# First block of a two-layer recurrent decoder step: setup, carried convolution state, first norm and first projection merged; mean squares from token rows

**Profile.** One profiled execution on the slowest core, in us unless ns is written; L12 is line 12 of the kernel. 1 busy time (PEld: TensorE's weight loads), 2 busy tenths in 40 slices (PEclk: granted clock), 3 DMA queues, 4 the chain that ended last, 5 costly groups with the idle time before them and its releaser, 6 DMA issues. The chain is left out here.

```text
span 3328.2 us, 35350 instructions
## 1 busy us (share of the span) xinstructions
PE 2948.6 (89%) x13465; PEld 1682.1 (51%) x13465; DVE 992.7 (30%) x2132; ACT 495.9 (15%) x868; POOL 89.3 (3%) x148
## 2 busy tenths in 40 slices
PE   6999998979995999999978869987996996979995
PEld 4676766633332677676752254445445443533333
DVE  1202131021112232210045564446456443221113
ACT  2012110021111111001021121121112110021113
POOL 0000000000000000000000000000000000000000
PEclk9999968989996999999988779987997998989997
DMA  3333415189995533343319918955991995388994
GB/s 120 111 117 103 152 44 191 27 322 370 351 384 218 185 116 99 97 137 117 123 44 404 413 66 328 405 199 187 402 382 50 368 408 210 136 317 353 375 389 148
DMA packets 287073, 745.95 MB, mean 224 GB/s; under 512 B 45440, under 2 KB 89052, under 8 KB 277700
## 3 DMA queue, kind: packets, MB, share of 16 engines
q1 hardware_dynamic: 273756, 673.85, 54.7%
q0 software_dynamic: 8960, 65.02, 4.9%
q10 hardware_dynamic: 4224, 5.24, 0.4%
HBM read 673.04 MB, written 196.82 MB: 261 GB/s over the span
## 5 line engine op out<-in xcount | busy, mean ns | idle before, releaser
L2406 DVE SCALAR_TENSOR_TENSOR ring<-ring,small,psum 128x512 f32<-128x512 f32 x512 | 355.7, 744 | 409.5 <-PE psum L2340 408.7
L1127 PE MATMUL psum<-x_norm,ring 128*128 128x320 f32 x1280 | 350.3, 436 | 4.0 <-DVE x_norm L286 4.0
L1127 PEld LDWEIGHTS psum<-x_norm,ring 128*128 128x128 f32 x1280 | 245.3, 192 | 107.9 <-issue 8.4
L1755 PE MATMUL psum<-x_norm,ring 128*128 128x320 f32 x1024 | 279.2, 435 | 6.1 <-DMA ring<-in_l_w_up 6.1
L353 PE MATMUL psum<-x_norm,ring 128*128 128x320 f32 x1024 | 278.7, 436 | 4.0 <-DVE x_norm L286 4.0
L1755 PEld LDWEIGHTS psum<-x_norm,ring 128*128 128x128 f32 x1024 | 195.5, 191 | 88.4 <-DMA ring<-in_l_w_up 6.6
L353 PEld LDWEIGHTS psum<-x_norm,ring 128*128 128x128 f32 x1024 | 196.2, 192 | 86.5 <-issue 6.4
L353 PE MATMUL psum<-arena,ring 128*128 128x320 f32 x768 | 210.3, 437 | 14.7 <-DMA ring<-in_l_w_down 8.4
L2340 PE MATMUL psum<-ring 72*128 72x512 bf16 x512 | 182.1, 406 | 31.7 <-DVE ring L2406 22.5
L2329 PE MATMUL psum<-ring,x_norm 128*32 128x256 f32 x2048 | 173.2, 412 | 29.3 <-DMA ring<-in_state_mlstm_C 28.7
L686 PE MATMUL psum<-ring,x_norm 128*64 128x512 f32 x896 | 197.0, 595 | 0.0
(11 more groups left out here) (418 smaller groups left out, 2785.0 us busy)
## 6 DMA issues: line engine op xcount, KB each, us to landing
ring<-in_state_mlstm_C SPq DMA_DIRECT2D x256, 512.0 KB, 8.0
out_s_m_C<-ring SPq DMA_DIRECT2D x256, 512.0 KB, 6.8
ring<-in_l_w_up SPq DMA_DIRECT2D x64, 1024.0 KB, 5.2
ring<-in_moe_w_gate SPq DMA_DIRECT2D x112, 512.0 KB
ring<-in_moe_w_up SPq DMA_DIRECT2D x112, 512.0 KB
arena<-in_moe_w_down SPq DMA_DIRECT2D x112, 512.0 KB
arena<-in_moe_w_gate SPq DMA_DIRECT2D x96, 512.0 KB
arena<-in_moe_w_up SPq DMA_DIRECT2D x96, 512.0 KB
```

What stands on the lines that cost most here:

```text
L1127: mm = pe.matmul(m.psum[:, t, 0:T], slots[:, s, k, t * P:(t + 1) * P], m.XN[:, KPS * s + k, :], start=(s == 0 and k == 0), stop=(s == SLOT ...
L1755: mm = pe.matmul(m.psum[:, t, 0:T], slots[:, s, k, t * P:(t + 1) * P], m.XN[:, KPS * s + k, :], start=(s == 0 and k == 0), stop=(s == SLOT ...
L2406: dve.scalar_tensor_tensor(part_c, part_c, wcol[:, h, bass.ds(b, 1)], m.psum[:, 5 + e, :], ALU.mult, ALU.add).then_inc(updated, 1)
```

**Old kernel.**

| what | value |
|---|---|
| time, median of 3 runs | 3326.33 us (3321.7 to 3330.8) |
| span of the profiled execution, its first to its last instruction | 3328.2 us |
| mean granted TensorE clock over the span | 0.919 |
| TensorE busy over the span | 2948.6 us (89%) |
| VectorE, ScalarE, GpSimd busy | 992.7, 495.9, 89.3 us |

**Reference program.**

```python
def rmsnorm(x, g):
    xf = x.astype(jnp.float32)
    y = xf * lax.rsqrt(jnp.mean(xf * xf, axis=-1, keepdims=True) + EPS)
    return (y * g.astype(jnp.float32)).astype(x.dtype)

def rglru_gla_mixer(xn, lru_buf, lru_h, gla_S, w_in, lru_conv_w, lru_conv_b, ...):
    proj = xn @ w_in
    xa, ga, q, k, v, g, alr = jnp.split(proj, SPLIT0, axis=-1)
    xc, new_buf = causal_conv(xa, lru_buf, lru_conv_w, lru_conv_b)
...
    x = x + mixer(rmsnorm(x)); x = x + hier_moe(rmsnorm(x))      # each of two layers
```

**Change tried.**

`setup` and `Conv.begin` for the first layer go; their loads, transposes and copies move into the block of `first_projection`. The DMA queue of SyncE now issues the three tiles of x, one tile of parameters, the first four weight slots, the other parameters, the convolution state and the rest in this order; ScalarE's own queue issues the tile of parameters that holds the norm gains. ScalarE squares each token tile as it lands (128 x 2048, with a running sum per token), VectorE and ScalarE make the reciprocal root of three columns, and TensorE spreads them over the partitions by three matmuls with the identity. TensorE turns the chunks of x through three PSUM banks; the later parameters are turned after chunk 8 and the state after chunk 15. VectorE norms each chunk when ScalarE has copied it. `constants` and `route_tables` hold the instructions that GpSimd and VectorE had in `setup`, and `add_state` those that VectorE had in `Conv.begin`. The later layer still calls `Conv.begin`, and all later norms are as before.

```diff
-def setup(nc, m, I):
...
+def constants(m, pool, consts):
+    pool.memset(m.ones[:, :], 1.0)
+    pool.memset(m.causal32[:, :], 1.0)
+    pool.drain()
+    pool.affine_select(m.ident[:, :], m.ones[:, :], [[1, P]], ALU.is_equal, 0.0, base=0, channel_multiplier=-1)
+    pool.affine_select(m.causal[:, :], m.ones[:, :], [[1, P]], ALU.is_ge, 0.0, base=0, channel_multiplier=-1)
...
+def route_tables(m, dve):
+    count = m.route[:, 2 * NE:2 * NE + OVER]
+    dve.tensor_tensor_scan(count, m.ones[:, 0:OVER], m.ones[:, 0:OVER], 0.0, ALU.mult, ALU.add)
...
+    def load_state(self, sp, state, rows, state_in):
+        sp.dma_start(rows[0:24, :], state.rearrange("a b r d -> (a b r) d")).then_inc(state_in, 16)
+
+    def turn_state(self, pe, rows, bank, turned):
+        half = min(self.chunks, 16)
+        for c in range(self.chunks):
+            mm = pe.transpose(self.m.psum[:, bank + c // half, (c % half) * 24:(c % half) * 24 + 24],
+                              rows[0:24, c * P:(c + 1) * P], self.m.ident[0:24, 0:24])
+        mm.then_inc(turned, 1)
+
+    def spread_bias(self, dve):
+        n = self.chunks
+        dve.tensor_copy(self.xout[:, :, T_P:T],
+                        self.m.prm[:, self.b:self.b + n].unsqueeze(2).to_broadcast([P, n, B * T_S]))
+        dve.drain()
+
+    def add_state(self, dve, bank, tmp):
...
-    conv.begin(nc, I["state_lru_conv"], view(m.arena, 18200, W_LRU), view(m.ring, 0, LC, B, 3))
+    x_tok = view(m.arena, 0, 3, D)
+    prow = view(m.arena, 3 * D, len(PARAM_TILES), P)
+    state_rows = view(m.arena, 18460, W_LRU)
+    squares = [view(m.xn, 0, D), view(m.xn, D, D), view(m.spare, 0, D)]
+    rstd = view(m.arena, 21120, T)
+    rstd_tok = view(m.small, 1040, 3)
+    PRM_BANK = (0, 1, 3, 0, 2)
...
-        norm = Norm(m, ctx, "norm_mix_g", 0, m.XN)
...
+        def load_params(engine, i):
+            at = 0
+            for name, k in PARAM_TILES[i]:
+                src = I[name]
+                letters = " ".join("abcd"[:len(src.shape)])
+                src = src.rearrange(f"{letters} -> ({letters})") if len(src.shape) > 1 else src
+                engine.dma_start(prow[at:at + k, i, :], src.rearrange("(k p) -> k p", p=P)).then_inc(prm_in[i], 16)
+                at += k
 
         @block.gpsimd
         def _(pool):
+            pool.memset(rstd_tok, 0.0)
+            constants(m, pool, consts)
             pool.memset(wa, 0.0)
             pool.memset(wx, 0.0)
             pool.drain().then_inc(blank, 1)
@@ -1084,8 +1072,15 @@
             def load(i, s):
                 sp.dma_start(slots[:, s, :, :], w_p[:, s, :, i * 512:(i + 1) * 512]).then_inc(landed[s], 16)
 
+            for j in range(2):
+                sp.dma_start(x_tok[:, j, :], I["x_prompt"][0, j * P:(j + 1) * P, :]).then_inc(x_in[j], 16)
+            sp.dma_start(x_tok[0:64, 2, :], I["x_sample"].rearrange("b t d -> (b t) d")).then_inc(x_in[2], 16)
+            load_params(sp, 1)
             for s in range(SLOTS):
                 load(0, s)
+            for i in range(2, len(PARAM_TILES)):
+                load_params(sp, i)
+            conv.load_state(sp, I["state_lru_conv"], state_rows, conv_in)
             sp.dma_start(wt, I["l0_w_in"][0][:, IN0C * P:IN0].rearrange("(k p) n -> p k n", p=P)).then_inc(tail_in, 16)
             sp.dma_start(wa2[0:RANK, :], I["l0_gla_wa2"].rearrange("a r n -> (a r) n")).then_inc(w2_in, 16)
             sp.wait_ge(blank, 1)
@@ -1120,7 +1115,7 @@
                     pe.wait_ge(landed[s], 16 * i + 16)
                     for k in range(KPS):
                         if i == 0:
-                            pe.wait_ge(norm.normed, KPS * s + k + 1)
+                            pe.wait_ge(normed, KPS * s + k + 1)
                         for t in range(TPB):
                             if i and s == 0 and k == 0:
                                 pe.wait_ge(w_kept, TPB * (i - 1) + t + 1)
@@ -1135,8 +1130,40 @@
                 for c in chunks:
                     pe.matmul(m.psum[:, 4 + c % 4, 0:T], w[:, c, :], xc[:, c, :], start=True, stop=True).then_inc(prod, 1)
 
-            norm.tensor(pe)
+            def turn_params(i):
+                k = sum(n for _, n in PARAM_TILES[i])
+                pe.wait_ge(prm_in[i], 16 * len(PARAM_TILES[i]))
+                pe.transpose(m.psum[:, PRM_BANK[i], 0:k], prow[0:k, i, :],
+                             m.ident[0:k, 0:k]).then_inc(prm_turned, 1)
+
+            pe.wait_ge(consts, 1)
+            for c in range(DC):
+                if c >= 3:
+                    pe.wait_ge(x_kept, c - 2)
+                for j, (t0, n) in enumerate(TILES):
+                    if c == 0:
+                        pe.wait_ge(x_in[j], 16)
+                    last = pe.transpose(m.psum[:, 4 + c % 3, t0:t0 + n], x_tok[0:n, j, c * P:(c + 1) * P],
+                                        m.ident[0:n, 0:n])
+                last.then_inc(x_turned, 1)
+                if c == 0:
+                    turn_params(0)
+                if c == 2:
+                    pe.wait_ge(inverted, 1)
+                    for j, (t0, n) in enumerate(TILES):
+                        mm = pe.matmul(m.psum[:, 2, t0:t0 + n], rstd_tok[0:n, j:j + 1].to_broadcast([n, P]),
+                                       m.ident[0:n, 0:n], start=True, stop=True)
+                    mm.then_inc(spread, 1)
+                if c == 8:
+                    pe.wait_ge(prm_kept, 1)
+                    pe.wait_ge(normed, 1)
+                    for i in range(1, len(PARAM_TILES)):
+                        turn_params(i)
+            pe.wait_ge(conv_in, 16)
+            conv.turn_state(pe, state_rows, 7, conv_turned)
+            pe.wait_ge(prm_kept, len(PARAM_TILES))
             group(0)
+            pe.wait_ge(x_kept, DC)
             group(1)
             pe.wait_ge(tail_in, 16)
             for k in range(DC):
@@ -1186,11 +1213,30 @@
                     act.activation(dst[:, c, :], m.psum[:, 4 + c % 4, 0:T], ACT.Sigmoid,
                                    bias=param(m, ("l0_lru_ba", "l0_lru_bx")[q], c)).then_inc(expd, 1)
 
+            def keep_params(i):
+                k = sum(n for _, n in PARAM_TILES[i])
+                act.wait_ge(prm_turned, i + 1)
+                act.copy(m.prm[:, i * P:i * P + k], m.psum[:, PRM_BANK[i], 0:k]).then_inc(prm_kept, 1)
+
+            load_params(act, 0)
+            act.wait_ge(consts, 1)
+            for j, (t0, n) in enumerate(TILES):
+                act.wait_ge(x_in[j], 16)
+                act.activation(squares[j][0:n, :], x_tok[0:n, j, :], ACT.Square,
+                               accum_out=rstd_tok[0:n, j:j + 1]).then_inc(squared, 1)
+            keep_params(0)
+            act.wait_ge(var, 1)
+            act.activation(rstd_tok, rstd_tok, ACT.Sqrt).then_inc(root, 1)
+            for c in range(DC):
+                act.wait_ge(x_turned, c + 1)
+                act.copy(m.x[:, c, :], m.psum[:, 4 + c % 3, 0:T]).then_inc(x_kept, 1)
+                if c == 8:
+                    for i in range(1, len(PARAM_TILES)):
+                        keep_params(i)
             act.wait_ge(negs, 1)
             act.activation(tl, tl, ACT.Exp, scale=-1.0).then_inc(expd, 1)
             act.drain()
             act.activation(tl, tl, ACT.Ln, bias=1.0).then_inc(expd, 1)
-            norm.scalar(act)
             keep(0)
             keep(1)
             act.wait_ge(tail_done, 1)
@@ -1233,9 +1279,27 @@
 
         @block.vector
         def _(dve):
+            dve.wait_ge(consts, 1)
+            route_tables(m, dve)
+            dve.wait_ge(squared, 3)
+            dve.tensor_scalar(rstd_tok, rstd_tok, 1.0 / D, EPS, ALU.mult, ALU.add).then_inc(var, 1)
+            dve.wait_ge(root, 1)
+            dve.reciprocal(rstd_tok, rstd_tok)
+            dve.drain().then_inc(inverted, 1)
+            dve.wait_ge(spread, 1)
+            dve.tensor_copy(rstd, m.psum[:, 2, 0:T])
+            dve.wait_ge(prm_kept, 1)
+            dve.drain()
+            for c in range(DC):
+                dve.wait_ge(x_kept, c + 1)
+                dve.scalar_tensor_tensor(m.XN[:, c, :], m.x[:, c, :], param(m, "norm_mix_g", c), rstd,
+                                         ALU.mult, ALU.mult).then_inc(normed, 1)
+            dve.wait_ge(prm_kept, len(PARAM_TILES))
             dve.scalar_tensor_tensor(tl, lam, -1.0, lam, ALU.mult, ALU.max)
             dve.drain().then_inc(negs, 1)
-            norm.vector(dve)
+            conv.spread_bias(dve)
+            dve.wait_ge(conv_turned, 1)
+            conv.add_state(dve, 7, view(m.ring, 0, LC, B, 3))
             dve.wait_ge(expd, 2)
             dve.tensor_scalar(c8, lam, -1.0, 0.0, ALU.mult, ALU.max)
             dve.drain()
...
-        setup(nc, m, I)
```

More of the change, by code:

```diff
@@ new lines, in constants @@
+def constants(m, pool, consts):
[4 more added lines that the diff above has]
+    pool.affine_select(m.causal[:, :], m.ones[:, :], [[1, P]], ALU.is_ge, 0.0, base=0, channel_multiplier=-1)
+    pool.drain()
```

(72 more changed lines are left out.)

**Effect.** Change in run time: -0.51%.

| | kernel before | kernel after |
|---|---|---|
| median at first | 3327.05 us (4 runs, 3321.7 to 3330.8) | 3311.39 us (4 runs, 3303.92 to 3312.82) |
| ratio, 95% interval | | 0.9949 [0.9935, 0.9963] |
| median in two later series | 3327.94 us (22 runs) and 3326.58 us (9 runs) | 3305.64 us and 3306.18 us (5 runs each) |
| their ratios, 95% intervals | | 0.9937 [0.9924, 0.9951] and 0.9941 [0.9927, 0.9954] |
| span of the profiled execution | 3328.2 us | 3302.2 us |

The change is faster, by about half a per cent. The size came out as 15.7 us at first and as 22.3 and 20.4 us in the two later series. All 14 runs of the changed kernel together have a median of 3306.6 us and reach from 3303.92 to 3315.84 us; the execution profiled in the first series is the fastest of them, so the 26 us between the two profiled spans show the upper end of the saving.

What follows compares the result with a forecast made beforehand. TensorE's first weight matmul was taken to bound the kernel: root 15, transposes 12, late parameters 1.3, state 1.05 and wait 1.5 put it at 31 us, 25 us ahead of 56.34, giving 3301 us, between 3291 and 3311.

Steps and rivals of the forecast that it cites:

- What bounds the stretch: Input projection: TensorE runs almost without gaps once its weight matmuls start, at 56.34 us, so moving that start sets the gain.
- The sum for the start, 31 us: Ahead of the first weight matmul: root spread, 13 chunk transposes, late parameters, state and a wait put its start at 31 us.
- the root spread at 15 us: Norm of x: last rows land at about 9.5 us, sums stand at about 12, root, reciprocal and spread at about 15.
- the allowance of 1.5 us: Mid-transpose wait for late parameters, which queue behind 4.2 MB of weights and land at about 21 us: 1.5 us.
- That the first group might stay at the lower clock: First 64 weight matmuls: all at 1.2 GHz would take 35 us more, giving 3336 us; slower overall had chance 0.02.
- Nothing in the later code takes it back, 25 us: Behind the first group: groups keep their order and all else moves with them, so the whole 25 us is kept.
- the estimate from the 320-wide and 8-wide rows: ScalarE's square of a 128x2048 token tile, estimated from narrower ScalarE rows at about 1.9 us.

**Why the prediction was right about the start and too high about the gain.**

The measured outcome has one main cause: the first weight matmul started at 32.2 us instead of 56.3 us, and the end followed it to within a few microseconds. Two variants bear this out. With the old blocks and only the new mean squares it started 12.8 us earlier than before and the kernel took 13.2 us less; with the merged block held back by idle waiting until 57.1 us the whole gain was gone (3332.75 us against 3327.94 us before).

**What bounds the stretch: right.** The prediction said that TensorE, once it has begun on the weights, runs without gaps. In the projection it was busy for 369.3 of 370.1 us before and 368.1 of 368.9 us after.

**The sum for the start, 31 us: right to 1.2 us, but with two misses that covered each other.** It had the root spread at 15 us, let the transposes of chunks 3 to 15 follow it, and allowed 1.5 us of waiting for the late parameters, which were to land at about 21 us. The root was spread at 15.1 to 16.9 us, because the last rows of x landed only at 11.1 us and not at 9.5; and the last parameters landed at 24.6 us. TensorE came to them so late that it waited no more than 1.2 us; with this wait their four transposes took 2.5 us, where 1.3 and 1.5 us had been summed. In the variant with the merged block and the old norm, which has no root to wait for there, it waited 3.9 us for them (3.48 and 0.39), they landed at 24.9 us, and the transposes ended no sooner. So the chain that sets the start is 24.6 us, 7 chunks (6.4 us) and the state (1.05 us): with a root on time the allowance of 1.5 us would have been too small, and that the sum came out is in part luck. The late parameters queue behind 4.2 MB of weights, as was said, and their issue was held up too: the issue of the 32 KB of one parameter took 3.62 us on SyncE, right behind the four weight slots. Whether this delayed their landing no run shows.

```profile
5.07 4.71 SPq L1073 DMA_DIRECT2D ring<-in_l_w_in  x4
...
9.82 3.62 SPq L1059 DMA_DIRECT2D arena<-in_state_lru_h  x1
```

(the queue of SyncE in the timeline of the changed kernel: start, duration of the issue.) The Trainium skill, DMA: Bandwidth & Descriptors, section on queues, rings and completion order, states that each DMA engine consumes descriptors in ring order; the trace agrees: the last of the four weight slots landed at 23.0 us, and the small loads issued behind it at 23.4, 23.7 and 24.6 us.

**Both halves of the change are needed: not said in the prediction.** New mean squares alone moved the start by 12.8 us and left a wait of 8.1 us for weights; the merged block with the old norm moved it by 5.3 us and left 16.9 us of norm behind the transposes. Together they moved it by 24.2 us, 6 us more than the two alone.

**That the first group might stay at the lower clock: rightly held unlikely.** The prediction priced the whole group at the lower level at 35 us more. By the start times in the two traces, the first 8 of its 64 matmuls (two instructions each) took 6.85 us before and 7.35 us after, the next 8 took 4.31 us in both. So the slow beginning cost 2.5 and 3.0 us, not 35. In the changed kernel the weight loads show the change of level, from one in 0.53 us to one in 0.27 us:

```profile
37.14 0.34 PEld L1122 LDWEIGHTS psum<-x_norm,ring 128*128 128x128 f32 x1 [0.20 <-issue]
37.67 0.34 PEld L1122 LDWEIGHTS psum<-x_norm,ring 128*128 128x128 f32 x1 [0.20 <-issue]
38.18 36.80 PEld L1122 LDWEIGHTS psum<-x_norm,ring 128*128 128x128 f32 x137 [0.17 <-issue]
```

(the changed kernel's timeline from 0 to 75 us: start, duration, count.) The record of the granted clock has the rise to the upper level at 38.1 us there and at 61.3 us in the kernel before, 6.0 and 5.0 us behind the first matmul of the group. The Trainium skill, TensorE: Matmul & The Clock Gate, Part 1, states that the lower rate is the default and that activity releases it, with a point of change that varies from run to run; the two traces agree with their 6.0 and 5.0 us.

**"Nothing in the later code takes it back, 25 us": the step that was mis-sized.** The gain of 25 us is right for the pair of profiled executions (26 us) but not for the medians, which gave 15.7 us at first and 22.3 and 20.4 us in two more series. The 15.7 us are in part the draw: three of the first four runs took 3310 us or more, and three of the ten later ones. The prediction took the 2902 us behind the projection as fixed. They are not: the same changed program spent 2901.1, 2901.6 and 2911.5 us there in three traced executions, with the same 12017 matmuls, and in the longest one TensorE was busy 12.6 us longer and idle 1.9 us less than in the shortest, at the lower clock for 559 instead of 523 us. In one stage of 150 matmuls a granted clock of 0.74 instead of 0.84 made 40.1 us out of 35.9 us, while the other engines did their work in the same time. No wait was found that is new in the changed kernel and large enough: over eight traces of six kernels TensorE's idle time behind the projection lay between 345.6 and 351.0 us, and two more blocks in the program did not make it faster (3307.7 us against 3306.2 us beside it).

**Open.** Each kernel with the merged block lies a little above what its start explains: the median of the changed kernel's 14 runs (3306.6 us) by about 3 us, the held-back kernel by 4 us, the merged block with the old norm by 3 us (it gained 2.4 us for 5.3 us of start). The old blocks with the new mean squares do not (13.2 us for 12.8 us), but that interval is 8 to 17 us. So a small loss that comes with the merged block is a rival to mere spread, and it is neither shown nor ruled out. That time at the lower clock goes with the longer stretch is shown for the traced executions; that the merged kernels have more of it is not. Over all runs whose clock is on record the mean granted clock of the whole span was 0.9195 in the kernel before (31 runs), 0.9191 in the changed one (14) and 0.9205 in the held-back one (11). These are too close to settle it, the more so as the kernel before had some 10 us at the lower level ahead of the last stretch in its trace, which alone take 0.0015 off its mean.

**What to carry to other kernels.**

Find the first instruction behind which the bottleneck engine never waits again, and price a change at the front by what it moves that instruction; 12.8 us of start gave 13.2 us of time here. Look for small loads that are queued behind a large one: 144 KB of parameters, queued here behind 4 MB of weights and waited for in the middle of the transposes, kept the second half of these from beginning before 24.6 us, and in the variant with no root to wait for it began no sooner. A difference of under half a per cent is read from many runs, not from one pair of traces: the two profiled spans said 26 us, the medians 16 to 22.

**What the runs showed of the chip.**

How long TensorE is granted the lower of its two levels (1.2 GHz) differs between executions of one program, and the sum matters: 36 us more at the lower level (559 against 523) went with 12.6 us more of TensorE's busy time and 10.4 us more time. Idle time took up only 1.9 us of the difference; in one stage of 150 matmuls, 4.5 us more of busy time made the stage 4.2 us longer.

ScalarE's squares with a running sum over 128 x 2048 took 1.91 us, as the estimate from the 320-wide and 8-wide rows had said (1.9 us), and each was followed by a separate read of the accumulator of 0.19 us:

```profile
7.18 1.91 ACT L1225 ACTIVATE x_norm<-arena 128x2048 f32<-128x2048 f32 x1
...
9.00 0.19 ACT L1225 ACTIVATION_READ_ACCUMULATOR x_norm<-arena 128x1 f32 x1
```

(the changed kernel's timeline, start and duration.)
